# Neighbourhood attention with the values as stationary operand, and the first input loads in one queue

**Profile.** How to read it: one execution, slowest core, us unless ns; L and a number is a source line. 1 busy time by engine, 2 the same in 40 slices (tenths; PEclk the granted TensorE clock), 3 DMA queues, 4 the chain that set the end, 5 groups by cost and what they waited for, 6 DMA issues and landing times.

```text
span 2098.9 us, 36993 instructions; the slowest of 8 cores (2083.0 to 2098.9 us)
## 1 busy us (share of the span) xinstructions
PE 1932.2 (92%) x13308; PEld 970.2 (46%) x13308; DVE 982.8 (47%) x1509; ACT 1105.1 (53%) x1612; POOL 315.4 (15%) x423
## 2 busy tenths in 40 slices
PE   1698999999999888999998999999999897899999
PEld 0244665444444354444443466644444344544444
DVE  0676556632233376633247755574313345664311
ACT  1578997532036676532037799953202676753200
POOL 1353111000014300000014411100000440000000
PEclk8799999999999877999999999999999996699999
DMA  8687655285356762286354675536633667224451
GB/s 151 150 153 167 112 104 97 41 147 110 70 90 133 169 207 81 41 144 110 72 93 107 167 155 102 102 61 110 126 71 76 131 157 212 105 41 81 82 110 50
DMA packets 62474, 235.40 MB, mean 112 GB/s; under 512 B 18144, under 2 KB 18272, under 8 KB 39776
## 3 DMA queue, kind: packets, MB, share of 16 engines
q0 software_dynamic: 34160, 155.29, 43.0%
q1 hardware_dynamic: 28144, 77.75, 10.6%
HBM read 350.55 MB, written 37.75 MB: 185 GB/s over the span
## 4 chain that ended last, share of the span: by engine, by line
PE 71%; ACT 10%; DMA 8%; DVE 5%; issue 5%; POOL 1%; DVEq 0%; ACTq 0%; SPq 0%; POOLq 0%
PE ps L917 21%; PE ps L903 21%; ACT work L1002 7%; PE ps L707 7%; PE ps L891 5%; PE ps L770 4%; PE ps L714 3%; PE ps L857 3%; DMA nk<-work 2%; DMA xT_sb<-xT 2%; PE ps L752 2%; DMA slab<-w_qk 1%; DMA nv<-vst 1%; PE ps L676 1%; PE ps L725 1%
## 5 line engine op out<-in xcount | busy, mean ns | idle before, releaser
L903 PE MATMUL ps<-hT,slab 128*128 128x512 bf16 x2048 | 446.5, 379 | 2.8 <-ACT hT L961 2.8
L917 PE MATMUL ps<-work,slab 128*128 128x512 bf16 x2048 | 443.2, 379 | 0.0
L1002 ACT ACTIVATE work<-ps 128x1024 bf16<-128x1024 f32 x320 | 304.7, 1024 | 26.7 <-PE ps L752 25.4
L917 PEld LDWEIGHTS ps<-work,slab 128*128 128x128 bf16 x2048 | 200.4, 98 | 241.6
L903 PEld LDWEIGHTS ps<-hT,slab 128*128 128x128 bf16 x2048 | 199.4, 98 | 242.6 <-issue 4.6
L707 PE MATMUL ps<-hT,slab 128*128 128x512 bf16 x1024 | 253.4, 389 | 26.6 <-ACT hT L961 19.2
L770 PE MATMUL ps<-work 128*128 128x129 bf16 x2560 | 205.7, 223 | 2.4 <-issue 1.5
L1236 DVE SCALAR_TENSOR_TENSOR xT_sb<-ps,modT,xT_sb 128x512 f32<-128x512 f32 x64 | 48.1, 751 | 304.0 <-PE ps L917 304.0
L770 PEld LDWEIGHTS ps<-work 128*128 128x128 bf16 x2560 | 149.1, 98 | 75.5 <-issue 68.4
L950 ACT ACTIVATE sqs<-xT_sb 128x512 bf16<-128x512 f32 x70 | 44.1, 629 | 256.7 <-DVE xT_sb L1236 225.9
L707 PEld LDWEIGHTS ps<-hT,slab 128*128 128x128 bf16 x1024 | 101.4, 99 | 156.6 <-issue 43.5
(11 more groups left out here) (132 smaller groups left out, 2195.0 us busy)
## 6 DMA issues: line engine op xcount, KB each, us to landing
slab<-w_fc POOLq DMA_DIRECT2D x64, 1024.0 KB, 8.6
slab<-w_ada POOLq DMA_DIRECT2D x48, 1024.0 KB, 9.2
slab<-w_qk POOLq DMA_DIRECT2D x16, 1024.0 KB, 10.9
nk<-work SPq DMA_DIRECT2D x64, 256.0 KB, 2.9
nv<-vst SPq DMA_DIRECT2D x64, 256.0 KB, 2.9
tabs<-bias SPq DMA_DIRECT2D x16, 1024.0 KB, 7.9
hT<-bias SPq DMA_DIRECT2D x16, 1024.0 KB, 6.1
slab<-w_v POOLq DMA_DIRECT2D x8, 1024.0 KB, 8.8
```

The lines of the kernel that those rows point to most:

```text
L903: ins = e.matmul(bank(n % 4), slab(it)[:, kc * 512 + (f % 4) * 128:kc * 512 + (f % 4) * 128 + 128], h3[:, kc, half(hf)], start=kc == 0, st ...
L917: ins = e.matmul(bank(g % 4), slab(it)[:, kc * 128:(kc + 1) * 128], h1T[:, kc, half(hf)], start=kc == 0, stop=kc == 31)
L1002: e.activation(out=PT[n % 160 % 6], in_=ps[:, 1024 * (n % 2):1024 * (n % 2) + 1024], func=AF.Exp, scale=0.125)._wait_ge(sd_mm, n + 1).then ...
```

**Old kernel.**

| what | value |
|---|---|
| time of 3 runs | 2098.37 us median (2096.23 to 2251.3) |
| the profiled execution | 2100.39 us, span 2098.9 us on the slowest core |
| TensorE (PE) busy | 1932.2 us, 92% |
| ScalarE (ACT) busy | 1105.1 us, 53% |
| VectorE (DVE) busy | 982.8 us, 47% |
| granted TensorE clock, mean of each core | 0.945 to 0.957 |
| one 128x512 product (L903), mean | 379 ns, 446.5 us for 2048 of them |
| value products of neighbourhood attention (L857) | 1408, 109.9 us |

**Task.**

```python
h = rms_norm(x, g) * (1 + scale) + shift          # scale, shift from silu(cond) @ w_ada
q, k, v = split(h @ w_qkv)                        # 16 heads of 64 in odd layers
q, k = rms_norm(q), rms_norm(k)                   # even layers: also a rotary turn by cos/sin tables
# odd layers, latent tokens: a window of 8 x 16 neighbours, and 256 cached context tokens
s_win = where(mask, q @ k_window * 64**-0.5 + bias, -1e30)
s_ctx = q @ k_ctx * 64**-0.5
p = softmax(concat(s_win, s_ctx))                 # one softmax over both
o = p_win @ v_window + p_ctx @ v_ctx
x = x + gate * (o @ w_o)
```

**Patch.** The product with the values is turned round: the values (128 x 64, one head) become the stationary operand and the probabilities the moving one, up to 512 columns at a time, so the result comes out transposed already. Head 0 of the pair goes to partitions 0 to 63 of a PSUM bank, head 1 to 64 to 127. The sums are a second set of products with 64 columns of ones as the stationary operand, into bank 7. At the unit's end ScalarE takes the natural logarithm of the sums and then the exponential of its negative, and VectorE multiplies with it; the transposes, the reciprocal on VectorE and the copies are gone. In the start, the first half of x, the first two rotary tables and the second half of x are issued on GpSimd's queue between the weight slabs, x's first half ahead of slab 1, tables and second half ahead of slab 5, and the waits that held them are gone.

```diff
 def na_order(l):
-    for u in range(16):
-        stream += [("ns", l, u, k) for k in (0, 2, 1, 3)]
-        if u > 0:
-            stream.append(("nt", l, u - 1))
-        stream.append(("ns", l, u, 4))
+    stream = [("ns", l, u, k) for u in range(16) for k in (0, 2, 1, 3, 4)]
     out = stream[:3]
     held = []
     for n, it in enumerate(stream):
+        u, k = it[2:]
         if n + 3 < len(stream):
+            if n % 5 == 3:
+                out.append(("nl", l, u))
             out.append(stream[n + 3])
...
+        if u > 0 and k == 0:
+            held.append(("nv",) + it[1:])
+            continue
+        out += held + [("nv",) + it[1:]]
+        held = []
+        if k == 4:
+            if u == 15:
+                out.append(("nl", l, u))
+            out.append(("ne", l, u))
...
 NA_PARTS = {
...
+    0: [(0, 0, 512, "c", False)],
+    1: [(0, 0, 512, "c", False)],
+    2: [(0, 0, 256, "g0", True), (256, 256, 256, "g3", True)],
+    3: [(0, 0, 128, "ex", True), (0, 128, 256, "g1", True), (256, 384, 128, "g1", False)],
+    4: [(256, 384, 128, "ex", True), (128, 0, 128, "g2", False), (256, 128, 256, "g2", True)],
...
 # SyncE
-            e.dma_start(out=xT[:, :, half(0)], in_=x_d[:, :, half(0)]).then_inc(x_ld[0], 16)
...
-                    if n == 0:
-                        e.wait_ge(slab_ld[slab_buf["qk", 0, 0]], 16 * slab_load["qk", 0, 0])
-                        e.dma_start(out=xT[:, :, half(1)], in_=x_d[:, :, half(1)]).then_inc(x_ld[1], 16)
...
 # GpSimd, loads of slabs
                     if n == 1:
-                        e.wait_ge(x_ld[0], 16)
+                        e.dma_start(out=xT[:, :, half(0)], in_=x_d[:, :, half(0)]).then_inc(x_ld[0], 16)
+                    if n == 5:
+                        e.dma_start(out=tab[0], in_=cos_d).then_inc(tab_first, 16)
+                        e.dma_start(out=tab[1], in_=sin_d).then_inc(tab_first, 16)
+                        e.dma_start(out=xT[:, :, half(1)], in_=x_d[:, :, half(1)]).then_inc(x_ld[1], 16)
                     b = slab_buf[it[1:]]
                     e.dma_start(out=slabs[b][:], in_=src_of[it[1]][it[2], it[3]]).then_inc(slab_ld[b], 16)
...
 # TensorE, values
-                    for p in range(2):
+                    for sums in (True, False):
                         if k == 0 and U >= 1:
-                            e.wait_ge(en_on, U)
...
-                            ins = e.matmul(ps[orow, o0:o0 + 65], PT[n % 80 % 6][:, p * 512 + col:p * 512 + col + w], V,
-                                           start=k == 0 and qb == 0, stop=k == 4 or (k == 3 and qb == 0 and w == 128),
-                                           skip_group_check=True)
+                            e.wait_ge(en_ln if sums else ot_n, U)
+                        for out0, col, w, blk, every in NA_PARTS[k]:
+                            for p in range(2):
...
+                                if sums:
+                                    V = work[:, 0:64] if every else work[:, 64:128]
+                                rows = slice(64 * p, 64 * p + 64)
+                                dst = ps[rows, 3072 + 512 * sums:3584 + 512 * sums]
+                                src = PT[n % 80 % 6][:, p * 512 + col:p * 512 + col + w]
...
+                                ins = e.matmul(dst, V, src, start=k == 0, stop=k == 4, skip_group_check=True)
                     ins.then_inc(av_n, 1)
-                elif kind == "nt":
...
 # ScalarE
+                elif kind == "nl":
...
+                    e.activation(out=tw[U % 2][:], in_=bank(7), func=AF.Ln)._wait_ge(av_n, 5 * (U + 1)).then_inc(en_ln, 1)
+                    e.activation(out=tw[U % 2][:], in_=tw[U % 2][:], func=AF.Exp, scale=-1.0) \
+                        ._wait_ge(en_ln, U + 1).then_inc(en_rz, 1)
...
 # VectorE
-                    e.reciprocal(out=rz4, in_=O[:, :, :, 64]).then_inc(en_rz, 1)
-                    e.tensor_tensor(out=twb[U % 2][:, 0:512].rearrange("p (b h e) -> p h b e", b=4, h=2),
-                                    in0=O[:, :, :, 0:64], in1=rz4.unsqueeze(3).to_broadcast([128, 2, 4, 64]),
-                                    op=ALU.mult)._wait_ge(en_rz, U + 1).then_inc(en_on, 1)
...
+                    e.tensor_tensor(out=qO[:, c, half(h)], in0=bank(6), in1=tw[U % 2][:], op=ALU.mult) \
+                        ._wait_ge(en_rz, U + 1).then_inc(ot_n, 1)
```

More of the change, by code:

```diff
@@ L121, in na_order @@
 def na_order(l):
-    stream = []
-    for u in range(16):
-        stream += [("ns", l, u, k) for k in (0, 2, 1, 3)]
-        if u > 0:
-            stream.append(("nt", l, u - 1))
-        stream.append(("ns", l, u, 4))
+    stream = [("ns", l, u, k) for u in range(16) for k in (0, 2, 1, 3, 4)]
     out = stream[:3]
@@ L130, in na_order @@
     for n, it in enumerate(stream):
+        u, k = it[2:]
         if n + 3 < len(stream):
+            if n % 5 == 3:
+                out.append(("nl", l, u))
             out.append(stream[n + 3])
[L133 to L143, removed]
+        if u > 0 and k == 0:
[7 more added lines that the diff above has]
+            out.append(("ne", l, u))
+            if u + 4 < 16:
+                out.append(("bt", l, u + 4))
+    return [("bt", l, 2), ("bt", l, 3)] + out, []
 def o_order(l, late):
@@ L299, in build_program @@
         for it in order:
-            if it[0] in ("ns", "nt") and it[1] == l:
+            if it[0] == "ns" and it[1] == l:
                 stream_na[it] = sum(1 for k in stream_na if k[1] == l)
@@ L374, in build_program @@
         Vsd = work[:, 8320:18720].rearrange("p (t h e) -> p t h e", t=10, h=8)
-        V1n = work[:, 0:8448].rearrange("p (t h e) -> p t h e", t=8, h=16)
-        Vsn = work[:, 8448:16896].rearrange("p (t h e) -> p t h e", t=8, h=16)
+        V1n = work[:, 128:8320].rearrange("p (t h e) -> p t h e", t=8, h=16)
+        Vsn = work[:, 8320:16512].rearrange("p (t h e) -> p t h e", t=8, h=16)
         kX = work[:, 16896:18944].rearrange("p (h c n) -> p h c n", h=2, c=8)
@@ L432, in build_program @@
         att_ld, ones_ok, tab_ld, tab_ok = sem("att_ld"), sem("ones_ok"), sem("tab_ld"), sem("tab_ok")
+        tab_first = sem("tab_first")
         lam_p, lam_mm, lam_e = sem("lam_p"), sem("lam_mm"), sem("lam_e")
@@ L442, in build_program @@
                              "ed_on", "ed_tr", "ot_d")]
-        sn_mm, add_n, ex_n, av_n, en_rz, en_on, en_tr, ot_n = [
-            sem(k) for k in ("sn_mm", "add_n", "ex_n", "av_n", "en_rz", "en_on", "en_tr", "ot_n")]
+        sn_mm, add_n, ex_n, av_n, en_ln, en_rz, ot_n = [
+            sem(k) for k in ("sn_mm", "add_n", "ex_n", "av_n", "en_ln", "en_rz", "ot_n")]
         o_mm, o_dve = sem("o_mm"), sem("o_dve")
@@ L489, in sync_program @@
                         e.wait_ge(add_n, 48)
[L490 to L493, removed]
-                    if n == 0:
-                        e.wait_ge(slab_ld[slab_buf["qk", 0, 0]], 16 * slab_load["qk", 0, 0])
-                        e.dma_start(out=xT[:, :, half(1)], in_=x_d[:, :, half(1)]).then_inc(x_ld[1], 16)
+                        e.dma_start(out=tab[0], in_=cos_d).then_inc(tab_ld, 16)
+                        e.dma_start(out=tab[1], in_=sin_d).then_inc(tab_ld, 16)
                 elif kind == "bt":
@@ L573, in pool_program @@
                                 .then_inc(att_ld, 16)
[L574 to L580, removed]
+                        e.memset(work[:, 0:64], 1.0)
+                        e.tensor_copy(out=work[:, 64:128], in_=flagb[:, 0:64]).then_inc(ones_ok, 1)
                     else:
@@ L801, in pe_program @@
                         old = na_slot[l, R - 3]
-                        if old[0] == "ns" and old[3] < 2:
+                        if old[3] < 2:
                             e.wait_ge(ex_n, nth[old] + 1)
-                        elif old[0] == "ns":
+                        else:
                             e.wait_ge(add_n, 48 * (l // 2) + 3 * old[2] + old[3] - 1)
-                        else:
-                            e.wait_ge(ot_n, nth[old] + 1)
                     ex0 = 64 if h == 0 else 0
@@ L860, in pe_program @@
-                    ins.then_inc(av_n, 1)
-                elif kind == "nt":
[L862 to L876, removed]
+                            e.wait_ge(en_ln if sums else ot_n, U)
@@ new lines, in pe_program @@
+                        for out0, col, w, blk, every in NA_PARTS[k]:
+                            for p in range(2):
+                                head = 2 * c + p
+                                if blk == "c":
+                                    V = Vsn[:, k, head]
+                                elif blk == "ex":
+                                    V = Vsn[:, 2 + h, head]
+                                elif every:
+                                    V = V1n[:, 4 * h + int(blk[1]), head]
+                                else:
+                                    V = Vsn[:, 3 + 2 * h + int(blk[1]), head]
+                                if sums:
[3 more added lines that the diff above has]
```

(35 more changed lines are left out.)

**Forecast.** It took the start to be bound by a chain of loads and the attention's pace by ScalarE. Gains of 12 + 2 x 2 = 16 us gave 2082 us, with a range of 2064 to 2102.

**After the run.** New time over old: 0.9867, so faster.

The changed kernel takes 2070.47 us in the median of 4 runs (2068.99 to 2094.63); the ratio to the kernel before is 0.9867 with a 95% interval of 0.9844 to 0.9891, that is 27.9 us of 2098.37. Runs in which a die of the chip was held back are left out of the ratio on both sides. The profiled execution took 2069.5 us, with a span of 2067.9 us on its slowest core.

What follows compares the result with a forecast made beforehand.

Steps and rivals of the forecast that it cites:

- the start's 12 us: Kernel start: second half of x lands near 65 us, not 84.5; 12 us of the 28 won, as TensorE awaits slabs.
- the attention's 4 us: Neighbourhood attention, two layers: 2 us each for the stage's shorter end and better clock; TensorE's gain mostly swallowed.
- ScalarE as the new limit: Attention unit: ScalarE gains a logarithm and an exponential of some 0.58 us each, against half a copy; near 6.5 us a unit.
- The halves of the array: Attention: the two heads' value products overlap, like half-array score products of 512 columns that end within 0.38 us.
- The saving that was forecast from the overlap: Attention, a tile's sums and values: about 0.45 us at full clock, 0.9 us at half, against 1.04 us for ten old products.
- The way to the other side: Attention: no overlap, low clock, unit about 9 us, kernel about 2163 us; chance of slower by over 2% 0.04.

**Why the prediction was right and where it was wrong.**

The main cause of the measured 27.9 us is the granted clock of TensorE in the two neighbourhood attentions. Before, its mean was 0.74 over the middle of the first of them, now it is 1.00. The attention's part of the change alone brought 2097.76 us down to 2076.78 us, and the kernel before with nothing changed but useless products put into TensorE's gaps, which raised the clock to 0.99, came down to 2078.23 us. The new order of the first loads makes the rest, 6 to 7 us.

- *The time and its side.* A gain of 16 us was forecast, with 2082 us; it became 27.9 us and 2070.47 us, within the range and within 2%, but well off the middle. Both terms of the sum were wrong in size, the start's 12 us by some 5 us too much and the attention's 4 us by some 17 us too little; that the total stayed in the range is owed in part to their opposite signs and to the width of the range.
- *The start, 12 us.* Right in its mechanism, too large in its size. The second half of x was expected near 65 us and was there by 63.7 us; TensorE was expected to wait for the weight slab queued behind it, and waits 10.1 us for it. Over the profiled kernels the first score product came some 8 us earlier with the new order of the loads (175.7 to 177.6 us before, 167.1 to 168.8 us after). The slowest core keeps 6 to 7 us of this where the attention's clock is steady: with the turned-round product the new order of the loads brought 2076.78 us to 2070.47 us, with the old one and useless products 2078.23 us to 2071.22 us. With the old attention unchanged only 4.5 us showed (2097.76 to 2093.22 us, an interval of the ratio that reaches beyond 1), and 6 us in the mean of the cores.
- *The attention, "2 us a layer for the shorter end of the stage and its better clock".* This term failed. It measured about 10 us a layer: 7 to 9 us in the stage, 1 to 2 us in the output projection behind it. The forecast let ScalarE's added work swallow TensorE's gain: a unit, the work for two heads and 512 queries, was put at 6.5 us, the old pace. Two readings went wrong. The old pace, 6.6 us a unit, was taken for one steady pace, partly at half clock. It is the mean of units of 7.51 us at 1.2 GHz (granted clock 0.50), of 5.84 to 6.16 us at 2.4 GHz (1.00) and of some in which the clock changes, and the question was which of them the change would leave. And the new pace was put together by adding durations, 6.5 us; the instructions of ScalarE follow each other a little closer than they last, and a unit takes 6.15 us. The half microsecond between the old mean and the new pace, over 15 units and two layers, is the term that was counted as swallowed.
- *ScalarE as the new limit.* Right: it is busy for 78.22 of 80 us, while TensorE, at 59.91 us, has time to spare. The new form is not faster than the old form at full clock: with the loads in the new order and the old product kept at its clock by useless products the kernel took 2071.22 us.
- *The halves of the array.* The two heads' products, in the two halves of the output's partitions, do overlap, as forecast. TensorE's timeline of the changed kernel has four products of 512 columns, two for each head, in the time below. One after another the last would end some 1.03 us after the first began: three steps of 0.218 us, which a product of that size on the whole array takes of the engine (446.5 us for 2048 of them), and the 0.379 us of the last.

```profile
763.34 0.62 PE L859 MATMUL ps<-work 128*64 128x512 bf16 x4
```

The Trainium skill says, on the page "TensorE: Matmul & The Clock Gate", in Part 3, "Packing small matmuls", that products with K or M under 128 can run at the same time in tiles of the same array; the trace agrees with this 0.62 us.

The saving that was forecast from the overlap did not come. A key tile's sums and values were put at 0.45 us, against 1.04 us for ten old products, read in a unit in which the clock changed (mean 0.64); at 1.00 such a group takes 0.80 us. The turned-round product took 106.1 us of TensorE, 0.66 us for each of the 160 tiles; the old one took 109.9 us at its swinging clock and 90.2 us, 0.56 us a tile, where useless products kept the clock up.

- *The way to the other side,* no overlap and a low clock with about 9 us a unit, did not come. A unit of 10 us did appear in the run in which VectorE formed the reciprocals of the sums in 3.36 us each: TensorE waited 45.7 us for them in one layer, its clock fell to 0.66, and the kernel took 2186.45 us.

On the clock the page "TensorE: Matmul & The Clock Gate" of the Trainium skill says in Part 1, "The HAM clock gate": "the default state is throttled, and activity releases the throttle." The runs agree: the old product with added work is at a granted clock of 0.99, without it at 0.74.

What stays open is which part of the new form keeps the clock up: TensorE is busy for 75% of the time there, less than before, and no run takes the form's parts one by one. With a wait of some 3 us put into each unit, by the reciprocals on VectorE, the form lost it. Open too is the share of the new pace that is the logarithm and the exponential on ScalarE. Taking them away without making a longer wait elsewhere was not tried.

**What to carry to other kernels.**

Before a stage's pace is explained by a chain of waits, look at the granted clock of that stage in short windows: where it swings, the mean time of a unit is a mixture, and the time at full clock, read from the quick units, is what a change can win. A cheap probe is work for TensorE that nobody reads, put where it waits anyway and in a bank that nobody reads then; if that makes the kernel faster, the clock was the limit. Where the slowest core decides, look at the mean of the cores as well: with the old attention the new order of the loads gained 6 us in the mean of the cores, and 4.5 us on the slowest, which its interval does not tell from nothing.

**What the runs showed of the hardware that was not expected.**

- TensorE's busy share does not tell its clock: 83% busy at a mean of 0.74 in the attention before, 75% at 1.00 in the changed one, since products last longer at the low clock: a group of ten old value products of 65 columns took 1.12 us at 755.5 us, in the stretch at 0.50, and 0.80 us at 808.9 us, in that at 1.00.
- Useless products gave 19.5 us: eight of 128x256 in 15 of the 16 units took 1.05 us as a group and made units shorter, from 6.7 us in the mean to about 6.0 us behind the first.
- A reciprocal on VectorE of 128x512 took 3358 ns, where a product of the same size with a PSUM operand took 691 ns; the logarithm and the exponential on ScalarE took 0.60 and 0.63 us, one right behind the other. The Trainium skill says on the page "VectorE: DVE Perf Modes", in the section "First, the fixed hardware budget", that the reciprocal is an iterative divide with a repeat count of 8; the trace agrees in that it is several times slower, 4.9 times by these two durations.
